# A row stride of 264 elements, ScalarE issuing attention's weight loads, and a first contraction in two halves

### What is the reference?

```python
h = rmsnorm(x, p['g_mix'])
z = h @ p['w_in']                                   # 1024 x 2560
xa, ga, q, k, v = jnp.split(z, ...)
ya = rg_lru(causal_dwconv(xa_ext, ...), ...) * gelu(ga)
q = partial_rope(q, pos); k = partial_rope(k, pos)
yb = attend(q, k, v)                                # three dilated windows (128,1), (512,4), (2048,16), softmax-combined
x = x + concatenate([ya, yb]) @ p['w_out']          # 1024 x 1024
h = rmsnorm(x, p['g_ffn'])
uf = h @ p['w_ffn_gate']                            # 1024 x 3072
uc = causal_dwconv(uf_ext, ...)
x = x + (gelu(uc) * (h @ p['w_ffn_up'])) @ p['w_ffn_down']
```

### What does the change do?

Three parts. The buffers h_hi and h_lo (which later hold h2 and y) get rows of 264 elements, of which 262 (or 256, or 260 from the third) are read. Attention's weight halves, masks and x1 are issued by ScalarE at fixed steps of its own program, so that SyncE has only the values to load there. At the start, x and the first three weight tiles are loaded, split and contracted in two halves of k, `gains` is issued first and by SyncE, and chunk 0's mean square comes a tile later. Besides, one split of a gate/up weight tile on ScalarE and one on VectorE is moved ahead of the second norm's root and reciprocal. The core of the diff:

```diff
+WP = 264
...
-RAW, RAW0, SPLIT = 4, 7, 5
+RAW, RAW0, SPLIT, EARLY, MS0_T = 4, 7, 5, 3, 4
...
-        WB, XB, LB, PB = KD * W * 4, -(-JT * (XW + HA) * 4 // 32) * 32, JT * XW * 4, JT * W * 4
+        WB, XB, LB, PB = KD * WP * 4, -(-JT * (XW + HA) * 4 // 32) * 32, JT * XW * 4, JT * W * 4
...
-        h_hi = [place(f"h_hi{i}", at_h + 2 * i * WB, [P, KD, W], F32R) for i in range(2)]
-        h_lo = [place(f"h_lo{i}", at_h + (2 * i + 1) * WB, [P, KD, W], F32R) for i in range(2)]
+        h_hi = [place(f"h_hi{i}", at_h + 2 * i * WB, [P, KD, WP], F32R)[:, :, 0:W] for i in range(2)]
+        h_lo = [place(f"h_lo{i}", at_h + (2 * i + 1) * WB, [P, KD, WP], F32R)[:, :, 0:W] for i in range(2)]
...
             def load_w0(t):
-                if t == RAW0:
-                    e.wait_ge(w00_lo, 2)
-                elif t > RAW0:
-                    e.wait_ge(w0_lo, t - RAW0)
+                if RAW0 <= t < RAW0 + EARLY:
+                    e.wait_ge(w00_lo, EARLY + t - RAW0 + 1)
+                elif t >= RAW0:
+                    e.wait_ge(w0_lo, t - RAW0 - EARLY + 1)
                 e.dma_start(w_raw0[t % RAW0][:], a["w0"][t]).then_inc(w0_loaded[t % RAW0], 16)
...
-            e.dma_start(xh[:, khalf(0)], a["x_past"][0, :, khalf(0)]).then_inc(x0_loaded[0], 16)
-            e.dma_start(w_raw0[0][:], a["w0"][0]).then_inc(w00_loaded, 16)
-            e.dma_start(xh[:, khalf(1)], a["x_past"][0, :, khalf(1)]).then_inc(x0_loaded[1], 16)
-            for t in range(1, RAW0):
+            e.dma_start(gains[:], a["gains"]).then_inc(gains_loaded, 16)
+            for h in range(2):
+                e.dma_start(xh[:, khalf(h)], a["x_past"][0, :, khalf(h)]).then_inc(x0_loaded[h], 16)
+                for t in range(EARLY):
+                    e.dma_start(w_raw0[t][:, khalf(h)], a["w0"][t, :, khalf(h)]).then_inc(w00_loaded[EARLY * h + t], 16)
+            for t in range(EARLY, RAW0):
                 load_w0(t)
...
                 load_values(u)
-                e.wait_ge(scored, u + 1)
-                if u == 5:
-                    e.dma_start(msk_halo[:], a["mask_halo"]).then_inc(msk_loaded[0], 16)
-                elif u == 6:
-                    e.dma_start(msk_smp[:], a["mask_smp"]).then_inc(msk_loaded[1], 16)
-                else:
-                    n = {3: 1, 4: 2, 7: 3}[u]
-                    load_s_half(AT_OUT + n, 0)
-                    e.wait_ge(masked, sets(u - 1) + 1)
-                    load_s_half(AT_OUT + n, 1)
-            e.wait_ge(ya_done, 3)
-            for i in range(2):
-                e.wait_ge(turned, sets(UNITS - 2 + i))
-                e.dma_start(x1[64 * i:64 * i + 32], a["x_own"][64 * i:64 * i + 32]).then_inc(x1_loaded, 16)
-                e.wait_ge(valued, UNITS - 1 + i)
-                e.dma_start(x1[64 * i + 32:64 * i + 64], a["x_own"][64 * i + 32:64 * i + 64]).then_inc(x1_loaded, 16)
             e.wait_ge(turned, sets(UNITS))
...
-            for i in range(4):
-                e.wait_ge(x0_loaded[i // 2], 16)
-                for k in (2 * i, 2 * i + 1):
+            for h in range(2):
+                e.wait_ge(x0_loaded[h], 16)
+                for k in range(KD // 2 * h, KD // 2 * h + KD // 2):
                     e.activation(h_hi[0][:, k, 0:C], xh[:, k], ACT.Copy, scale=gains[:, 0, k:k + 1]).then_inc(hi0_done, 1)
-                if i < 2:
-                    e.wait_ge(w00_loaded, 16)
-                    e.activation(w_hi[0][:, khalf(i), 0:P], w_raw0[0][:, khalf(i)], ACT.Copy).then_inc(w00_hi, 1)
-            split_w0(1)
-            split_w0(2)
-            for i in range(4):
-                e.activation(sq_first[:, 2 * i:2 * i + 2], xh[:, 2 * i:2 * i + 2], ACT.Square).then_inc(sq0_done, 1)
-            for t in range(3, 3 * JT):
+                for t in range(EARLY):
+                    e.wait_ge(w00_loaded[EARLY * h + t], 16)
+                    e.activation(w_hi[0][:, khalf(h), t * P:t * P + P], w_raw0[t][:, khalf(h)], ACT.Copy).then_inc(w00_hi, 1)
+                for i in (2 * h, 2 * h + 1):
+                    e.activation(sq_first[:, 2 * i:2 * i + 2], xh[:, 2 * i:2 * i + 2], ACT.Square).then_inc(sq0_done, 1)
+            for t in range(EARLY, 3 * JT):
...
+                if i in (2, 3, 6):
+                    n = AT_OUT + {2: 1, 3: 2, 6: 3}[i]
+                    e.wait_ge(s_lo_done, n - RAW + 1)
+                    for h in range(2):
+                        e.dma_start(w_raw[n % RAW][HD * h:HD * h + HD], a["w"][n, HD * h:HD * h + HD]).then_inc(s_loaded[n % RAW], 16)
+                if i == 4:
+                    e.dma_start(msk_halo[:], a["mask_halo"]).then_inc(msk_loaded[0], 16)
+                if i == 5:
+                    e.dma_start(msk_smp[:], a["mask_smp"]).then_inc(msk_loaded[1], 16)
+                if i in (7, 8):
+                    e.wait_ge(ya_done, 3)
+                    for q in (4 * (i - 7), 4 * (i - 7) + 2):
+                        e.dma_start(x1[16 * q:16 * q + 32], a["x_own"][16 * q:16 * q + 32]).then_inc(x1_loaded, 16)
...
             ahead(AT_GU)
             after_out(KD - 1)
+            ahead(AT_GU + 1)
...
+                    if f:
+                        ahead(AT_GU + 2 * f + 1)
...
             split_h2(KD - 1)
             ahead(AT_GU)
+            ahead(AT_GU + 1)
...
             e.wait_ge(gains_loaded, 16)
-            for k in range(KD):
-                e.wait_ge(hi0_done, k + 1)
-                e.scalar_tensor_tensor(out=h_lo[0][:, k, 0:C], in0=xh[:, k], scalar=gains[:, 0, k:k + 1],
-                                       in1=h_hi[0][:, k, 0:C].bitcast(F32), op0=ALU.mult, op1=ALU.subtract).then_inc(lo0_done, 1)
-                if k in (1, 3):
-                    at_ = khalf(k // 2)
-                    e.wait_ge(w00_hi, k // 2 + 1)
-                    e.tensor_tensor(w_lo[0][:, at_, 0:P], w_raw0[0][:, at_], w_hi[0][:, at_, 0:P].bitcast(F32), ALU.subtract).then_inc(w00_lo, 1)
-            split_w0(1)
-            split_w0(2)
+            for h in range(2):
+                for k in range(KD // 2 * h, KD // 2 * h + KD // 2):
+                    e.wait_ge(hi0_done, k + 1)
+                    e.scalar_tensor_tensor(out=h_lo[0][:, k, 0:C], in0=xh[:, k], scalar=gains[:, 0, k:k + 1],
+                                           in1=h_hi[0][:, k, 0:C].bitcast(F32), op0=ALU.mult, op1=ALU.subtract).then_inc(lo0_done, 1)
+                for t in range(EARLY):
+                    at_ = slice(t * P, t * P + P)
+                    e.wait_ge(w00_hi, EARLY * h + t + 1)
+                    e.tensor_tensor(w_lo[0][:, khalf(h), at_], w_raw0[t][:, khalf(h)], w_hi[0][:, khalf(h), at_].bitcast(F32), ALU.subtract).then_inc(w00_lo, 1)
             for i in range(1, 4):
...
-                for j in range(JT):
+                for j in range(EARLY if c == 0 and first == 0 else 0, JT):
                     t = first + j
                     if c == 0:
-                        if t:
-                            e.wait_ge(w0_lo, t)
-                        if t == 3:
+                        e.wait_ge(w0_lo, t - EARLY + 1)
+                        if t == MS0_T:
...
+            for h in range(2):
+                for t in range(EARLY):
+                    e.wait_ge(w00_lo, EARLY * h + t + 1)
+                    s = slice(t * P, t * P + P)
+                    for k in range(KD // 2 * h, KD // 2 * h + KD // 2):
+                        last = product(ps[:, t, 0:C], w_hi[0][:, k, s], w_lo[0][:, k, s], h_hi[0][:, k, 0:C], h_lo[0][:, k, 0:C], k == 0, k == KD - 1)
+                    if h:
+                        last.then_inc(xa_done, 1)
```

More of the change, by code:

```diff
@@ L239, in build @@
         w0_hi, w0_lo, xa_scaled, tabled = sem("w0_hi"), sem("w0_lo"), sem("xa_scaled"), sem("tabled")
-        w00_loaded, w00_hi, w00_lo = sem("w00_loaded"), sem("w00_hi"), sem("w00_lo")
+        w00_hi, w00_lo = sem("w00_hi"), sem("w00_lo")
+        w00_loaded = [sem(f"w00_loaded{i}") for i in range(2 * EARLY)]
         zeroed, gw_zeroed, gw_hi_done, gw_lo_done, sp_step = (sem(x) for x in ("zeroed", "gw_zeroed", "gw_hi_done", "gw_lo_done", "sp_step"))
@@ L532, in split_h @@
                 if c == 1:
-                    e.wait_ge(w0_lo, 3 * JT - 1)
+                    e.wait_ge(w0_lo, 3 * JT - EARLY)
                 elif c < LAST:
@@ L543, in split_w0 @@
             def split_w0(t):
-                e.wait_ge(w0_loaded[t % RAW0], 16 * (t // RAW0) + (16 if t % RAW0 else 0))
+                e.wait_ge(w0_loaded[t % RAW0], 16 * (t // RAW0) + (16 if t % RAW0 >= EARLY else 0))
                 dst = (*w_hi, wv_hi)[t // JT][:, :, t % JT * P:t % JT * P + P]
@@ L647, in take_v @@
                     e.activation(dst, src, ACT.Copy).then_inc(v_out, 1)
-            e.dma_start(gains[:], a["gains"]).then_inc(gains_loaded, 16)
             e.wait_ge(eps_set, 1)
@@ L839, in _ @@
                 if f < FT:
-                    ahead(AT_GU + 2 * f + 1)
+                    if f:
+                        ahead(AT_GU + 2 * f + 1)
                     gate_tap(f)
@@ L915, in split_w0 @@
```

(5 more changed lines are left out.)

### What does the profiler show before the change?

One profiled execution on the slowest core, in us unless ns is written; L12 is line 12 of the kernel. 1 busy time (PEld: TensorE's weight loads), 2 busy tenths in 40 slices (PEclk: granted clock), 3 DMA queues, 4 the chain that ended last, 5 costly groups with the idle time before them and its releaser, 6 DMA issues.

```text
span 633.4 us, 13692 instructions; the slowest of 8 cores (627.0 to 633.4 us)
## 1 busy us (share of the span) xinstructions
PE 605.3 (96%) x5601; PEld 576.4 (91%) x5601; DVE 466.4 (74%) x798; ACT 370.9 (59%) x623; POOL 115.4 (18%) x181
## 2 busy tenths in 40 slices
PE   2999999999999999999999889999999999999994
PEld 2989999898998989999997668999999999999994
DVE  4887896969698695978587754877778777865432
ACT  4777555566755547484588664765655565554430
POOL 0070010101001010101013100233333333211122
PEclk9999999999999999999999999999999999999997
DMA  8923202121220212018894754746655565557601
GB/s 238 293 63 117 85 16 84 66 85 67 71 80 1 85 68 86 0 65 227 270 303 155 198 150 135 238 143 189 196 173 189 175 187 180 179 179 241 176 30 67
DMA packets 34535, 87.88 MB, mean 139 GB/s; under 512 B 8356, under 2 KB 12836, under 8 KB 33448
## 3 DMA queue, kind: packets, MB, share of 16 engines
q1 hardware_dynamic: 34328, 86.99, 44.5%
q10 hardware_dynamic: 144, 0.01, 0.0%
HBM read 77.45 MB, written 9.54 MB: 137 GB/s over the span
## 4 chain that ended last, share of the span: by engine, by line
PE 90%; DMA 3%; ACT 2%; issue 2%; DVE 1%; POOL 1%; POOLq 0%; SPq 0%; DVEq 0%; ACTq 0%
PE ps L1447 28%; PE ps L1449 27%; PE ps L1448 27%; DMA w_raw<-in_w 3%; PE ps L1654 2%; PE ps L1539 2%; PE ps L1628 2%; PE ps L1562 1%; DVE wv_lo L919 1%; PE ps L1662 1%; PE ps L1458 0%; ACT h_hi L658 0%; PE ps L1673 0%; ACT sq_first L665 0%; ACT xc L616 0%
## 5 line engine op out<-in xcount | busy, mean ns | idle before, releaser
L1447 PE MATMUL ps<-h_hi,w_hi 128*128 128x256 f32 (+1 forms) x512 | 145.6, 284 | 11.9 <-DVE w_lo L1075 11.9
L1447 PE MATMUL ps<-h_hi,s_hi 128*128 128x262 f32 (+1 forms) x512 | 146.6, 286 | 0.8 <-DVE ffr L1290 0.8
L1449 PE MATMUL ps<-h_hi,s_lo 128*128 128x262 f32 (+1 forms) x512 | 145.4, 284 | 0.0
L1448 PE MATMUL ps<-h_lo,s_hi 128*128 128x262 f32 (+1 forms) x512 | 145.3, 284 | 0.0
L1449 PE MATMUL ps<-h_hi,w_lo 128*128 128x256 f32 (+1 forms) x512 | 145.0, 283 | 0.0
L1448 PE MATMUL ps<-h_lo,w_hi 128*128 128x256 f32 (+1 forms) x512 | 144.6, 282 | 0.0
L923 DVE TENSOR_TENSOR s_lo<-w_raw,s_hi 128x1024 fp32r<-128x1024 f32 x88 | 108.0, 1231 | 22.5 <-ACT s_hi L559 22.4
L559 ACT ACTIVATE s_hi<-w_raw 128x1024 fp32r<-128x1024 f32 x88 | 92.1, 1050 | 31.8 <-PE ps L1449 24.0
L1447 PEld LDWEIGHTS ps<-h_hi,w_hi 128*128 128x128 f32 x512 | 97.6, 191 | 11.9 <-DVE w_lo L1075 11.9
L1447 PEld LDWEIGHTS ps<-h_hi,s_hi 128*128 128x128 f32 x512 | 96.8, 189 | 1.9 <-DVE ffr L1290 1.0
L1448 PEld LDWEIGHTS ps<-h_lo,w_hi 128*128 128x128 f32 x512 | 98.0, 191 | 0.0
(11 more groups left out here) (235 smaller groups left out, 1172.1 us busy)
## 6 DMA issues: line engine op xcount, KB each, us to landing
w_raw<-in_w SPq DMA_DIRECT2D x96, 512.0 KB, 4.1
xh<-in_x_past SPq DMA_DIRECT2D x6, 1024.0 KB, 5.3
keys_of_window<-rot SPq DMA_DIRECT2D x7, 512.0 KB, 3.1
values_of_window<-vst SPq DMA_DIRECT2D x14, 256.0 KB, 2.9
kf<-keys_of_window SPq DMA_DIRECT2D x5, 512.0 KB, 9.3
w_raw<-in_w SPq DMA_DIRECT2D x8, 256.0 KB, 4.7
rope<-in_rope_past SPq DMA_DIRECT2D x7, 256.0 KB, 3.6
ks<-in_cache_k SPq DMA_DIRECT2D x4, 448.0 KB, 7.6
```

Of the source, the lines that this page charges most:

```text
L1447: e.matmul(out, st_hi, mv_hi, start=first, stop=False)
L1448: e.matmul(out, st_hi, mv_lo, start=False, stop=False)
L1449: return e.matmul(out, st_lo, mv_hi, start=False, stop=last)
```

### How fast was the old version?

| what | value |
|---|---|
| time, median of 3 runs | 635.71 us |
| the profiled execution: its time, and the span of its slowest core | 635.15 us, 633.4 us |
| spans of the 8 cores | 627.0 to 633.4 us |
| mean granted clock of TensorE | 0.991 to 0.996 |
| TensorE matmul busy | 605.3 us (96%) |
| VectorE, ScalarE, GpSimd busy | 466.4, 370.9, 115.4 us |
| 0 to 10 us: DMA share, GB/s | 0.72, 164 |
| 10 to 16 us: DMA share, GB/s | 1.04, 363 |
| 16 to 24 us: DMA share, GB/s | 1.02, 283 |
| 24 to 32 us: DMA share, GB/s | 0.97, 305 |
| 320 to 360 us: TensorE, ScalarE busy | 37.92, 32.53 us of 40 |
| 360 to 400 us: TensorE, ScalarE busy; granted clock | 36.20, 22.89 us of 40; 0.96 |
| one `w_raw` half tile in attention (256 KB), issue to landing | 4.7 us median |
| the transfer `gains` at the start, issued by ScalarE | at 0.73 us; ScalarE resumes at 8.04 us |

### Faster or slower?

New time over old: 1.0027, so close to no change.

The changed kernel takes 637.80 us (median of 20 runs) against 635.64 us for the kernel before (20 runs). The ratio is 1.0027, with a 95% interval of 1.0016 to 1.0038: slower by about 1.7 us (the medians lie 2.2 us apart), where 633.0 us was forecast. Ratios and mean spans in this document leave out the few runs in which one die ran at a lower granted clock (one of the changed kernel's 20); medians leave out none.

What follows compares the result with a forecast made beforehand. TensorE was taken to bound the kernel, 605.3 us of 633.4 busy. The terms summed as 635.7 - 0.7 (start) - 1.0 (stride) - 0.6 (attention) - 0.4 (earlier split) = 633.0 us, range 628.8 to 636.5.

Steps and rivals of the forecast that it cites:

- within 0.3%: Whole kernel: the time stays within 0.3% of the kernel before, chance 0.29; faster had 0.58, slower 0.13.
- The start gains 0.7 us: Kernel start: first matmul about 1.5 us earlier, mostly lost to a longer wait for chunk 0's value weights; 0.7 us gained.
- The second half: Chunk 0's value weights: they already end a 0.8 us wait, so TensorE starting earlier mostly lengthens that wait.
- The stride gains 1.0 us: About 2,800 matmuls reading h, y or h2: some 0.4 ns less each from the new row length, 1.0 us gained.
- these tiles stay 8 bytes off: Up tiles, read from the third element: they stay 8 bytes off under the new stride.
- The gaps in attention are late instructions, and freeing SyncE's queue doesn't remove them: Attention's value matmuls: four gaps, 5.0 us, are late instructions, not late values; freeing SyncE's queue leaves them, other transfer times move them.
- The forecast gain of 0.6 us: Attention: other transfer times move the gaps, and a clock loss after one may come or go; 0.6 us gained.
- The earlier split at the second norm adds 0.4 us: Second norm: moving the weight tile split earlier gains 0.4 us.
- The other side: Attention's transfers bunch up, value matmul gaps double to 10 us and slow the clock, the start gives nothing: 638.5 us.

### Why was the prediction wrong?

The prediction gave 633.0 us with a range of 628.8 to 636.5. The measured 637.80 us (before: 635.64 us) lies above it, and the sign was wrong; the ratio of 1.0027 falls in its band "within 0.3%", which had a chance of 0.29.

**The main cause.** The kernel became slower because the new start makes TensorE reach chunk 0's value contraction 1.9 us later (mean of the 8 cores 38.63 us, before 36.77 us): the first root, behind which the value weights are split, comes 3.6 us later. With the new start alone the kernel is 0.62% slower than before (637.26 to 633.55 us, interval 1.0038 to 1.0086); with everything but the new start it is 0.43% faster (631.11 us, 0.9940 to 0.9973). So the start is the cause; the path by the values is not all of it. Between the profiled executions of the changed kernel and of the same kernel with the old start lie 4.8 us of mean span: 2.5 us up to the values, 0.4 us in the past chunks behind them, and 2.0 us in attention (41.0 against 39.1 us), where both run the same code. Whether that last part follows from the start or only varies between executions is not shown.

**"The start gains 0.7 us."** This is the step that failed. It counted a first matmul 1.5 us earlier and kept 0.7 us of that. It had two halves. The first, that the first matmul comes about 1.5 us earlier since less has to arrive, was wrong. It starts at 11.08 us on average, before at 10.36 (single cores lie from 8.2 to 12.2 us, so the 0.7 us is uncertain, but a gain of 1.5 us is not there). The transfers moved 0.25 MB a core in the first 4 us instead of 0.40, and 2.15 MB by 12 us instead of 2.63. With the 12 KB transfer of gains taken from the head of SyncE's queue again, the first 4 us give 0.41 MB and the first matmul is at 9.94 us, but from 8 to 12 us the rate stays at 290 GB/s (before 345). The rows of gains are 96 bytes long. The Trainium skill's page "DMA: Bandwidth & Descriptors", section Specifications, puts the smallest transfer for line rate at 512 B. The trace agrees as far as that the first 4 us with gains at the head show a transfer share of 0.52 (before 0.43) for fewer bytes. Why 8 to 12 us stay slower, when the tiles come in halves, was not separated further.

The second half, that an earlier TensorE would only wait longer for the value weights and so lose nothing, asked the right question and stopped too early: it took the moment at which those weights are ready as fixed. It isn't. They are split by ScalarE and VectorE in program order, and both stand in that order for the first root (of the norm of chunk 0), which needs chunk 0's mean square from TensorE. The change puts the mean square one tile later and lets TensorE finish tiles 0 to 2 together. ScalarE's wait for it rose from 1.5 to 4.1 us (means of 8 cores), and the root from 22.06 to 25.63 us. In the changed kernel the values follow the root by 12.4 to 12.9 us on six cores, and by 13.4 and 14.6 us on the two where ScalarE waits 0.8 and 2.0 us behind the root for transfers (0 to 0.3 us on the six). With the kernel before and only the mean square one tile later, the wait was 4.6 us, each core's values started 12.4 to 12.5 us after its root without one wait of ScalarE for a transfer between, and the kernel was 0.25% slower. There the values came only 0.35 us later than before; 0.7 us more was lost behind them, where on six of eight cores TensorE waited 0.4 to 0.5 us for GpSimd's low part of the convolved xa, made in a chain that also starts at the root. The diff has that line (MS0_T = 4) and the prediction put it at nothing.

**Two limits of nearly one height.** After the change the values wait for whichever comes last: the weights' transfers, or the work behind the first root, which takes 12.4 us. The new start moved both to a later time, so undoing one gave little. With the mean square early again, the root came 3.3 us earlier, the values 1.2, and ScalarE waited for transfers instead; the ratio was 1.0024. With the old transfers and the new order of work it was 1.0046: ScalarE then waited for whole tiles ahead of its squares, the root came at 26.79 us, and the values 12.4 to 12.5 us behind it on seven of eight cores. With only the transfer of gains put back on ScalarE's queue it was 1.0010. Only with all of the start put back was the kernel faster than before.

**The clock makes it dearer.** TensorE stands idle for the value weights 1.1 to 3.3 us per core in the changed kernel, 0.0 to 1.0 before. On core 3 of the changed kernel, the one with 3.3 us, the granted clock then fell, and its six chunks took 224.25 us where the others took 222.7 to 223.1. With the start alone it was three cores of eight, after waits of 2.1 to 2.9 us; on core 5, after a wait of 2.8 us, the stretches (us, busy us of each engine, granted clock, transfer share, GB/s) read:

```profile
36.00:39.00 3.00, 0.24 (x3) 0.12 (x1) 3.00 (x4) 3.00 (x4) 2.75 (x4) 0.87 0.27 75
39.00:42.00 3.00, 3.00 (x7) 2.36 (x8) 3.00 (x9) 3.00 (x8) 2.40 (x8) 0.50 0.00 0
42.00:45.00 3.00, 3.00 (x8) 2.31 (x7) 2.93 (x5) 0.19 (x1) 2.66 (x5) 0.50 0.01 3
45.00:48.00 3.00, 3.00 (x14) 2.46 (x13) 3.00 (x8) 2.05 (x2) 2.58 (x6) 0.99 0.02 5
```

A clock of 0.50 is 1.2 GHz. A value matmul starts every 0.43 us there and every 0.23 us after it. That core's chunks took 226.35 us instead of 223.5. Since the metric is the slowest core, a loss on one core of eight can count in full. Over 19 timed runs of the changed kernel, 34 of 152 cores had a mean granted clock of 0.991 or less, with a mean span of 635.3 us; the 66 cores at 0.995 or more had 629.9 us. Of the kernel before, on two other chips, 5 of 320 cores were so low. So a lower clock goes with most of the changed kernel's slowest cores; where in the span those cores lost it, and how much of the 1.7 us it is, was not shown.

**"The stride gains 1.0 us."** Right in size, and the reason, that a row's start decides some tenths of a nanosecond a matmul, was nearly right. From chunk 0's values to the own chunk the kernel before took 223.5 us on all eight cores; with stride, ScalarE's issues and the earlier split, but the old start, 222.6 to 222.7 us on all eight. The mean distance from one matmul's start to the next, read from stretches of the timeline on three cores, went from 118.8 to 118.2 ns at 256 columns and from 122.1 to 121.4 ns at 262. At the 260 columns that begin with the third element it went up, from 121.3 to 122.0 ns, where the prediction had only said that these tiles stay 8 bytes off: under the old stride every second row was, under the new one every row is. Worked out: 1,344 matmuls at 0.6, 1,248 at 0.65 and 336 value matmuls at 0.65 ns gained, 576 at 0.7 ns lost, is 1.4 us. The matmuls on ff, whose rows weren't touched, stayed at 120.1 to 120.2 ns. The Trainium skill's page "SBUF — State Buffer", section "Door 1: The DMA port swizzle", says that SBUF has lines of 16 bytes and that each crossing to a new line costs. The trace agrees in direction: rows of 1048 bytes start on such a line every second time, rows of 1056 always, and from the third element never, and the three groups moved accordingly.

**"The gaps in attention are late instructions, and freeing SyncE's queue doesn't remove them."** It held. The gaps in attention's value matmuls are 3.8 us a core before and 3.8 us after (means of 8 cores). In the changed kernel with the old start they are 2.5 us, and with only gains moved back 4.6 us, so they do move between kernels with the same attention. The forecast gain of 0.6 us was a guess on that; the changed kernel did not have it, and what of the 0.43% belongs to it stays open. That the gaps are late instructions was argued, not tried.

**"The earlier split at the second norm adds 0.4 us."** Undersized. The 0.8 us wait of TensorE for `ffr` (a gated tile of the FFN that VectorE makes) stood on all eight cores in the three kernels without that split, and on none in the five with it.

**The other side.** The prediction named as its worst case, at 638.5 us, that attention's transfers bunch up and its gaps double. The time went to that side, but from the start, where it had counted on nothing worse than no gain; the gaps stayed at 3.8 us, so that 638.5 lies near 637.80 is luck. Nor does the sum give it: 635.7 + 5.0 for the doubled gaps, less 1.0 and 0.4, is 639.3 us before any loss of clock.

### What carries over to other kernels?

Before moving work at a kernel's start, list what each in-order engine waits for there, and not only what its first matmul waits for: an engine that stands for a result of TensorE holds up all that is behind it in its program, and moving that one result by a tile cost 0.25% by itself here. When a change moves two limits at once, undoing either alone proves nothing; put all of it back, then each part. And time the parts of a mixed change by themselves: all but the start was worth 0.4% here, which the start hid.

### What did the runs show of the hardware?

The start of a row matters to a matmul on fp32 data even at full pace. With rows of 1056 bytes in place of 1048, a matmul of 256 columns went from 118.8 to 118.2 ns and one of 262 from 122.1 to 121.4 ns; one of 260 columns that then always starts 8 bytes off went from 121.3 to 122.0 ns. A transfer of 12 KB in rows of 96 bytes at the head of the queue went with 0.15 MB less a core moved in the first 4 us. An idle wait of TensorE of 2.1 to 3.3 us was followed on four cores of sixteen (the changed kernel and the start alone) by 3 to 7 us at half the granted clock, and with gains back on ScalarE's queue on two cores of eight, after 2.4 and 3.4 us. On one core each of the changed kernel and of the latter a wait of 2.1 us was not.
